# Attention-out's rounded weights elsewhere, ring place 4 loaded earlier, and the memory keys inside the expert steps

**Profile.** One profiled execution on the slowest core, in us unless ns is written; L12 is line 12 of the kernel. 1 busy time (PEld: TensorE's weight loads), 2 busy tenths in 40 slices (PEclk: granted clock), 3 DMA queues, 4 the chain that ended last, 5 costly groups with the idle time before them and its releaser, 6 DMA issues.

```text
span 1020.2 us, 14548 instructions
## 1 busy us (share of the span) xinstructions
PE 896.4 (88%) x6120; PEld 660.8 (65%) x6120; DVE 455.0 (45%) x816; ACT 377.9 (37%) x592; POOL 13.2 (1%) x18
## 2 busy tenths in 40 slices
PE   7999999999888767668577766999999999999997
PEld 7989989854346322214122221488999999999886
DVE  6899767501010010101001010188666579888842
ACT  5569684310010100001000000348655766566632
POOL 1002000000000000000000000000100000000000
PEclk9999999999899978879887797999999999999999
DMA  9857867999999999999999999972524255654541
GB/s 332 283 211 141 289 230 298 393 407 428 416 409 428 421 427 422 428 424 429 427 419 429 422 429 424 402 282 83 183 97 155 88 164 195 202 179 166 188 184 42
DMA packets 80606, 305.48 MB, mean 299 GB/s; under 512 B 4259, under 2 KB 31012, under 8 KB 64930
## 3 DMA queue, kind: packets, MB, share of 16 engines
q1 hardware_dynamic: 76640, 298.82, 74.3%
q0 software_dynamic: 2448, 4.72, 2.6%
q10 hardware_dynamic: 1458, 1.07, 0.3%
HBM read 303.03 MB, written 1.05 MB: 298 GB/s over the span
## 4 chain that ended last, share of the span: by engine, by line
PE 64%; DMA 28%; DVE 4%; ACT 2%; SPq 1%; issue 1%; PEldq 0%; ACTq 0%; DVEq 0%
PE bank L1455 11%; DMA ring<-in_w_down_e_dram 9%; DMA ring<-in_w_gate_e_dram 9%; DMA ring<-in_w_up_e_dram 8%; PE bank L1111 7%; PE bank L1473 6%; PE bank L836 4%; PE bank L1335 3%; PE bank L1350 3%; PE bank L800 3%; PE bank L734 3%; PE bank L1169 3%; DMA qvpr<-in_w_down_e_dram 2%; PE bank L1141 2%; PE bank L707 2%; PE bank L987 2%
## 5 line engine op out<-in xcount | busy, mean ns | idle before, releaser
L1111 PE MATMUL bank<-ring,big 128*32 128x512 f32 x768 | 164.6, 709 | 79.1 <-DMA ring<-in_w_up_e_dram 41.7
L1111 PEld LDWEIGHTS bank<-ring,big 128*32 128x32 f32 x768 | 38.7, 127 | 197.2 <-issue 90.7
L356 DVE TENSOR_TENSOR ring_parts<-ring,ring_parts 128x2048 fp32r<-128x2048 f32 (+1 forms) x54 | 118.9, 2247 | 30.1 <-ACT ring_parts L348 29.7
L348 ACT ACTIVATE ring_parts<-ring 128x2048 fp32r<-128x2048 f32 (+1 forms) x53 | 96.7, 1874 | 47.5 <-DMA ring<-in_w_down_dram 21.5
L1455 PE MATMUL bank<-mrg_parts,ring_parts 128*128 128x256 f32 x640 | 82.3, 281 | 0.0
L2381 DVE TENSOR_TENSOR xT<-bank,xT 128x512 f32<-128x512 f32 x32 | 22.1, 691 | 131.0 <-PE bank L1155 131.0
L1455 PEld LDWEIGHTS bank<-mrg_parts,ring_parts 128*128 128x128 f32 x640 | 78.5, 189 | 0.0
L2338 DVE TENSOR_TENSOR big<-big,const 128x128 f32<-128x128 f32 x14 | 3.5, 289 | 153.5 <-PE bank L1098 153.5
L1111 PE MATMUL bank<-hs,big 128*32 128x512 f32 x128 | 69.9, 701 | 0.0
L1111 PE MATMUL bank<-qvpr,big 128*32 128x512 f32 x112 | 62.9, 716 | 1.1 <-DMA qvpr<-in_w_gate_e_dram 1.1
L1703 ACT ACTIVATE big<-bank 128x512 f32<-128x512 f32 x16 | 9.6, 597 | 138.3 <-PE bank L1031 138.3
(11 more groups left out here) (458 smaller groups left out, 1658.4 us busy)
## 6 DMA issues: line engine op xcount, KB each, us to landing
ring<-in_w_up_e_dram SPq DMA_DIRECT2D x24, 2048.0 KB, 28.8
ring<-in_w_gate_e_dram SPq DMA_DIRECT2D x24, 2048.0 KB, 22.5
ring<-in_w_down_e_dram SPq DMA_DIRECT2D x17, 2048.0 KB, 20.9
ring<-in_w_in_dram SPq DMA_DIRECT2D x12, 2048.0 KB, 14.6
ring<-in_w_up_dram SPq DMA_DIRECT2D x22, 1024.0 KB, 6.7
ring<-in_w_down_e_dram SPq DMA_DIRECT2D x12, 1024.0 KB, 20.4
ring<-in_w_down_dram SPq DMA_DIRECT2D x5, 2048.0 KB, 8.0
ring<-in_w_out_dram SPq DMA_DIRECT2D x4, 2048.0 KB, 12.6
```

Of the source, the lines that this page charges most:

```text
L348: signal(act.activation(pairs[stage][u % 3][0][:, part], raws[stage][u % 3][:, part], ACT.Copy), stage + "_hi")
L356: signal(eng.tensor_tensor(lo[:, part], raws[stage][u % 3][:, part], hi[:, part].bitcast(F32), ALU.subtract), name)
L1111: mm = pe.matmul(bank[part][CAP * j:CAP * j + CAP, :], xeT[:, c, CAP * j:CAP * j + CAP], w[j][c], start=(c == 0), stop=(c == DC - 1))
```

**Old kernel.**

| what | value |
|---|---|
| time, median of 3 runs | 1022.42 us (1021.7 to 1023.98) |
| span of the profiled execution | 1020.2 us |
| TensorE busy | 896.4 us (88%) |
| VectorE busy | 455.0 us (45%) |
| ScalarE busy | 377.9 us (37%) |
| chain that ended last | PE 64%, DMA 28%, DVE 4%, ACT 2% |
| read from HBM | 303.03 MB |

**Reference program.**

```python
# first block
merged = (gates[:, :, 0] * jnp.matmul(conv_out, w_conv_out[l])
          + gates[:, :, 1] * jnp.matmul(attn_out, w_attn_out[l]))      # "ao" is the second product
x = x + jnp.matmul(merged, w_out[l])                                   # "wo"
h2 = rms_norm(x, ffn_norm_g[l])
x = x + hierarchical_moe(h2, ...)   # 32 experts: w_gate_e, w_up_e [1024 x 512], w_down_e [512 x 1024]
# second block
h = h + memory_cross_attention(rms_norm_2(h, g_xa[l]), rms_norm_2(mem, g_mem[l]), ...)

def memory_cross_attention(xn, memn, w_q, w_kv, w_o):
    q = (xn @ w_q).reshape(B, S, XA_HEADS, XA_HEAD_DIM)
    k, v = jnp.split(memn @ w_kv, 2, axis=-1)      # k: eight "key tiles" of 128 columns
    ...
```

**Modification.** Four things are moved.

1. Attention-out's rounded weights ("hi") no longer take ring place 4: they go to the first half of `hT` and to parts of `att`. Place 4 is given free behind the product "mu", and expert unit 4 of the first step is loaded there. ScalarE's second and third rounding move from between the gates to behind the copies "aT1".
2. The memory is loaded to `qko` (not `att`) and stays there, scaled; TensorE turns it in the first expert step, between the gate and the up products, and not between two tiles of attention-out. ScalarE's eight copies of it move along.
3. Key tiles 4 and 5 are multiplied in the second expert step between gate and up, tiles 6 and 7 behind the second step's values. Both pairs of weights are loaded into the tail of `const` (1 MB each): the first pair once unit 5 of the first step has been used, the second once the first has been multiplied. Before, the first pair was loaded there early (and the second half of unit 5 after it), the second pair to `big`.
4. The order of the loads of the first step changes.

```diff
-            for i, last in ((1, ("gt", 11)), (0, ("gt", 11)), (3, ("gt", 11)), (None, ("gt", 11)), (2, ("gt", 15))):
+            load_pre(1, ("gt", 11))
+            load_pre(0, ("gt", 11))
...
+            def load_keys(first):
+                sp.dma_start(keys_w, w_xkv[:, :, P * first:P * first + 256]).then_inc(S["keys_in"], 16)
+
             def first_turn():
+                load_spare(1)
+                load_pre(2, ("gt", 15))
+                load_unit(0, 4)
+                load_pre(3, ("gt", 11))
                 load_unit(0, 6)
                 load_unit(0, 1)
-                load_unit(0, 4)
-                sp.wait_ge(S["merged"], 8)
-                sp.dma_start(late_w, w_xkv[:, :, 768:1024]).then_inc(S["keys_in"], 16)
+                sp.wait_ge(S["mem_step"], 2)
                 for u in (8, 0, 2, 3):
                     load_unit(0, u)
...
-                sp.wait_ge(S["keys_read"], 1)
-                load_spare(1)
...
+                    if step:
+                        sp.wait_ge(S["keys_full"], 2)
+                    else:
+                        sp.wait_ge(S["spare_used"], 1)
+                    load_keys(4 + 2 * step)
                 s, turn = KEY_UNIT
...
             filled(mm, ("mu", 0))
             split_gates(3, (0,))
+            freed.append(used[4])
...
-                if ms[0] == 5:
-                    turned_memory()
...
-            freed += [used[1], used[4], used[QVP]]
+            freed += [used[1], used[QVP]]
...
             freed.append(used[HS])
-            keys_by_chunks(4, range(4))
             pe.wait_ge(S["member"], 2)
...
-            keys_by_chunks(4, range(4, 6))
...
             gather(range(4))
-            keys_by_chunks(4, range(6, 8))
...
                     if part and first and step == 0:
-                        for use in (("kx", 4), ("kx", 5), ("cnt", 0)):
-                            copied(pe, use)
-                        late_keys()
+                        copied(pe, ("cnt", 0))
+                        turned_memory()
+                    if part and first and step == 1:
+                        late_keys(1, 2)
...
                             gather(range(4, 8))
-                            keys_by_chunks(5, range(8))
                 if not last:
+                    if first and step == 0:
+                        pe.wait_ge(S["mem_out"], 8)
                     pe.wait_ge(S["pick_step"], n * 2 + 4)
...
             for half_turn in range(2):
                 expert_step(0, half_turn, True)
                 memory_values(half_turn)
+            late_keys(2, 2)
             memory_keys()
...
             gates(14, 1)
-            round_attn_out(1)
             gates(15, 1)
-            round_attn_out(2)
...
                 move(("aT1", h), sq[:, 512 * h:512 * h + KEPT_W], KEPT_W)
+            round_attn_out(1)
+            round_attn_out(2)
             act.dma_start(memtok, A["mem_2"][0].rearrange("(t p) d -> p t d", p=P)).then_inc(S["mem_in"], 16)
             for h in range(4):
                 move(("o1", h), qko[:, (8 + h) * T:(9 + h) * T], T)
```

More of the change, by code:

```diff
@@ L109, in psum_plan @@
     uses += some("gt", 8, 12) + [("mu", 0), ("gt", 12), ("var", 0)] + some("gt", 13, 16) + some("s1", 4, 8) + some("aT1", 0, 2) + some("co", 0, 4) + some("aT1", 2, 4) + some("o1", 0, 4)
-    uses += some("co", 4, 5) + some("on", 0, 2) + some("co", 5, 8) + some("ao", 0, 5) + some("mT", 0, 4) + some("ao", 5, 8) + [("rb", 0)] + some("wo", 0, 4) + some("rt", 0, 2) + some("wo", 4, 8)
-    uses += [("n2", 0)] + [None] * 3 + some("h2t", 0, 4) + some("kx", 4, 5)
-    uses += some("pos", 0, 2) + [("cnt", 0)] + some("kx", 5, 6)
+    uses += some("co", 4, 5) + some("on", 0, 2) + some("co", 5, 8) + some("ao", 0, 5) + [None] * 4 + some("ao", 5, 8) + [("rb", 0)] + some("wo", 0, 4) + some("rt", 0, 2) + some("wo", 4, 8)
+    uses += [("n2", 0)] + [None] * 3 + some("h2t", 0, 4) + [None]
+    uses += some("pos", 0, 2) + [("cnt", 0)] + [None]
     uses += [None] * (-len(uses) % 8)
@@ L228, in two_blocks_kernel @@
         names = """x_hi x_lo in_hi in_lo h1_hi h1_lo ff_hi ff_lo pair_used h_hi h_lo up_val act_hi act_lo ident_in const_in par_in x_in x2_in g1_in small_in n1_root n1_diag mem_in out_done dve_step act_step zeroed squares normed lam_in
-                   sq_sums qk_ready s_max s_exp a_ready conved conv_dev conv_z conv_sig mem_root n2_inv out_hi out_lo mrg_hi mrg_lo x_gain mix_sum mix_hi mix_lo post_hi post_lo s_inv conv_out attn_out merged
+                   sq_sums qk_ready s_max s_exp a_ready conved conv_dev conv_z conv_sig mem_step n2_inv out_hi out_lo mrg_hi mrg_lo x_gain mix_sum mix_hi mix_lo post_hi post_lo s_inv conv_out attn_out merged
                    logits g_exp member rounds picked pick_step hid_step swt_full rows_full swt rows gate_sig
                    hidden hid_full hidT y_out comb_full added pos_f ang trig rope rows_zero f_abs first_up
-                   keys_early keys_read keys_in keys_full keys_out spare_in half_used down_early value_early w_first_in xq_hi xq_lo xq_sum gate_hi xq_scale gate_lo pool_in down_half last_half last_sum last_root vx_full vx_out c_rows z_pool y_mix up_conv up_sig""".split()
+                   keys_in keys_full keys_out mem_out spare_in spare_used half_used down_early value_early w_first_in xq_hi xq_lo xq_sum gate_hi xq_scale gate_lo pool_in down_half last_half last_sum last_root vx_full vx_out c_rows z_pool y_mix up_conv up_sig""".split()
         S = {n: sem(n) for n in names}
@@ L453, in two_blocks_kernel @@
         attn_hi, attn_lo = parts["vtok"], parts["qko"][:, 8 * T:12 * T]
+        ao_hi = [parts["hT"][:, 0:1024], parts["hT"][:, 1024:2048], parts["att"][:, 2048:3072], parts["att"][:, 3072:4096]]
         OUT_READY = [{a: len(AO_PARTS) + len(OUT_HI[0]) * u + i + 1 for i, (a, _, _) in enumerate(OUT_HI[u])} for u in range(2)]
@@ L491, in expert_used @@
             eng.wait_ge(used[s], m * 3 + turn + 2)
-        LATE_KEYS = (6, 7)
-        memtok = att[:, 2048:4096].rearrange("p (t d) -> p t d", t=TT)
+        memtok = qko[:, 0:2048].rearrange("p (t d) -> p t d", t=TT)
+        MEM_BANKS = (2, 3, 5, 6)
         mem_sq, mem_r, n2_r = st[:, 76:78], st[:, 78:80], st[:, 80:82]
@@ L497, in two_blocks_kernel @@
         keys_w = spare[1].rearrange("p (k n) -> p k n", k=8)
-        late_w = big[:, 1536:3584].rearrange("p (k n) -> p k n", k=8)
         g_row = const[:, CAT["dil_mask"][0]:CAT["gain_space"][1]]
@@ L532, in _, with load_pre @@
                 sp.dma_start(u512(ring[PLAIN_AT[i]]), src).then_inc(plain_landed[i], 16)
-            for i, last in ((1, ("gt", 11)), (0, ("gt", 11)), (3, ("gt", 11)), (None, ("gt", 11)), (2, ("gt", 15))):
+            def load_pre(i, last):
                 arrive(sp, last)
-                if i is None:
-                    sp.dma_start(keys_w, w_xkv[:, :, 512:768]).then_inc(S["keys_early"], 16)
-                    continue
                 src, s = pre[i], PRE_AT[i]
@@ L732, in scores @@
                 b = begin(pe, use)
-                for at, n, lhsT, rhs, first, last in parts:
+                for i, (at, n, lhsT, rhs, first, last) in enumerate(parts):
                     mm = pe.matmul(b[:, at:at + n], lhsT, rhs, start=first, stop=last)
+                    if i < len(parts) - 1:
+                        tell(mm)
                 filled(mm, use)
@@ L906, in turned_memory @@
             def turned_memory():
[L908 to L928, removed]
+                pe.wait_ge(S["mem_step"], 6)
+                for i, at in enumerate(MEM_BANKS):
+                    for c in range(2):
+                        for t in range(TT):
+                            mm = pe.transpose(bank[at][:, c * T + t * P:][:, 0:P],
+                                              memtok[:, t, (2 * i + c) * P:(2 * i + c + 1) * P], ident)
+                    mm.then_inc(S["mem_step"], 1)
+            w_lo = u1024(ring_r[1])
             for ms in (range(4),) + tuple((m,) for m in range(4, 8)):
-                if ms[0] == 5:
-                    turned_memory()
-                for which, (w, x) in enumerate(((w_hi, attn_hi), (w_lo, attn_hi), (w_hi, attn_lo))):
+                for which, x in enumerate((attn_hi, attn_hi, attn_lo)):
                     for kk in range(4):
@@ L940, in _ @@
                             b = begin(pe, ("ao", m)) if (which, kk) == (0, 0) else bank[PLACE[("ao", m)][0]]
-                            mm = pe.matmul(b[:, 0:T], w[:, kk, P * m:P * m + P], x[:, kk * T:kk * T + T],
+                            w = w_lo[:, kk] if which == 1 else ao_hi[kk]
+                            mm = pe.matmul(b[:, 0:T], w[:, P * m:P * m + P], x[:, kk * T:kk * T + T],
                                            start=(which == 0 and kk == 0), stop=(which == 2 and kk == 3))
@@ L1018, in _ @@
                 scores(use, [(0, NE, C(a), mem[t], i == 0, i == len(terms) - 1) for i, (a, t) in enumerate(terms)])
-            keys_by_chunks(4, range(4, 6))
             GATHER_BANKS = (5, 6)
```

(70 more changed lines are left out.)

**Estimate beforehand.** Transfers were taken to bound the kernel from about 198 to about 655 us; -1.9 - 2.5 + 2.5 gave about -1.9 us, in part lost to two roundings: 1020.8 us predicted, range 1016.5 to 1025.0.

**Effect.** The edit cost 0.69% of the run time.

The changed kernel takes 1029.1 us (1028.27 to 1030.76), the kernel before 1021.89 us in the same comparison: a ratio of 1.0069 with a 95% interval of 1.0057 to 1.0080. It is slower by about 7 us.

A forecast was written before the change was run, and what follows sets the result against it.

The forecast's parts named there:

- attention-out shorter: In attention-out TensorE loses 1.9 us of transposes, moving the first gate half's end from 200.6 to about 199 us: -1.9 us.
- small gaps closed: In the first expert step TensorE loses 3.5 and 7.1 us of key products, closing small gaps: some -2.5 us.
- 1 MB of keys later: Key tiles 6 and 7 (1 MB) are loaded behind the second expert step, in the transfer-bound stretch: +2.5 us.
- 2 MB early are mostly turned into idle transfers: Expert unit loaded some 35 us before 158.7 us; the emptier queue mostly idles, since the next places come free no earlier.
- the partial loss that was named: In attention-out, two roundings ahead of ScalarE's copies of its output were to take back part of the -1.9 us.
- The key products around the routing are fillers: Around the routing, the small key products seemed to be fillers behind VectorE; nothing was counted for them.
- The other side: Attention-out stalls 2 us and key tiles 6 and 7 (7.1 us) hold the last key place: about 1025.5 us; slower 0.17.

**Why the prediction was wrong.**

A gain of 1.6 us was forecast; the kernel became 7 us slower (1.0069, 1.0057 to 1.0080). The main cause is the place of the product of key tiles 6 and 7, for which the forecast's sum had nothing. It was put behind the second expert step's values, 7.17 us on TensorE's path at a moment when the transfer queue lives on the places that TensorE gives back. The key place, which the third step's unit 7 takes, was loaded again at 332.5 us and not at 324.1 us, the third step's gate part gave its four places back at 341.4 us and not at 333.1 us, and from 330 to 345 us only 277 GB/s were moved and not 416: 4.9 us of the stream. Moving the products of key tiles 4 to 7 to where TensorE waits for weights, all work kept, brought the kernel from 1029.1 to 1025.2 us (1.0036, 1.0020 to 1.0051) and that window to 403 GB/s. Cutting the product of tiles 6 and 7 to an eighth in its late place brought the window to 393 GB/s, but the time only to 1027.76 us (1.0056, 1.0039 to 1.0073); in the profiled execution of that run a low clock ahead of the stream took 1.6 us back.

The forecast added -1.9 us (attention-out shorter), -2.5 us (small gaps closed) and +2.5 us (1 MB of keys later). The windows of the traces give +0.4 us from 200 to 205 us in place of the first, +0.3 us from 205 to 330 us in place of the second, +2.3 us for the third (7.5 us of hole from 180 to 200 us, less 5.2 us moved earlier), +4.9 us for the late product, and -0.7 us behind 345 us, together 7.2 us.

- *2 MB early are mostly turned into idle transfers.* Right. The stretch from 140 to 160 us, nearly idle before, took 2.5 MB more; from 180 to 200 us 3.2 MB were missing, since the next places came free no earlier. With this unit loaded at its old time the kernel took 1029.97 us, 0.9 us more in the median and within the intervals, where 2 MB are 4.9 us of the stream.
- *1.9 us of transposes leave attention-out, so the first gate half ends at about 199 us and not at 200.6 us.* This step failed: it ended at 200.74 us, and the loads behind attention-out were issued at 158.95 us and not at 158.67 us. The gain became a wait of 1.7 us. In the chain (start us, us, what) the transposes (L727) before, and the wait in their place after:

```profile
152.06 1.92 PE bank L727 x16
153.99 4.31 PE bank L941 x36
```

```profile
153.59 0.43 DVE big L2189
154.06 4.52 PE bank L938 x36
```

TensorE waits for VectorE to empty the bank that its next product is written to: the kernel's table of banks keeps the transposes' four entries unused, so attention-out's sixth output tile takes the bank of the second, as before. VectorE emptied that bank at 153.34 us before and at 154.02 us after; TensorE would have come to it at 152.06 us before, so with this table some 1.3 of the 1.9 us, an estimate, stood in a wait from the start. The other 0.7 us fit the partial loss that was named: with the two roundings ahead of them ScalarE's later steps start 0.5 us late (137.32 for 136.79 us). Neither the roundings nor the four places were put to a run of their own.

- *The key products around the routing are fillers, which cost and give nothing.* They stood in a wait, but taking them away did change the time. Without them TensorE waited 2.15 us for the routing on VectorE, the gather began 1.2 us earlier, but at a granted clock down to 0.55 it took 3.33 us, where it had taken 1.95 us; nothing was gained. In other runs the clock stayed at 0.50 through the first gate half (5.34 us for 3.57 us, with the late product cut to an eighth and its load left out). In one, with the key products moved into the steps, it was up again ahead of the gather, and the gate half ended at 199.28 us. Where the late product was cut and its load left out, eight products of constants that nobody reads, put around the routing, brought the time from 1026.17 to 1022.35 us; on the changed kernel they brought 1027.36 us for 1029.1 us, within the intervals.
- *A faster TensorE in the first step closes 2.5 us of gaps.* This step failed. TensorE did get faster (the loads of the second step's down units were issued at 254.2 us and not at 262.0 us), but from 205 to 330 us 417 GB/s were moved, before 418, at a DMA share of 1.01: there was nothing to close.
- *1 MB of keys more in the saturated stretch costs 2.5 us.* Right in size: 2.3 us by the windows above. With the key products moved and the constant products in, 0.28% stays (1.0028, 1.0012 to 1.0044), about 2.9 us; with the load and most of the product out and the constant products in, nothing (1.0003). That these bytes cost nothing where the queue runs dry is argued and not shown: with the load left out and the product in its late place, nothing was gained (1030.2 us), but a low clock ahead of the stream disturbed the profiled execution of that run.
- *The other side: the late key product holds the key place until the queue runs dry, 1025.5 us.* This was the mechanism, and it should have been in the sum. Its condition was not worked out. The forecast took the whole stretch from 198 to 655 us as bound by transfers; in the chain before the change TensorE is the path from 287.3 to 324.1 us, and the new product was put into this part. Before the change the load of unit 7 into the key place was issued at 324.1 us and landed at 337.2 us, the gate part's places were given back at 333.1 us: by these rows some 4 us of queue, an estimate, against 7.2 us of new work on the path. The four places of the gate part, which come free just as much later, were overlooked.

What stays open: the rest that is left with the products moved (1.0036) is put down to the 1 MB, but was not taken apart; and how much the low clock costs the changed kernel is not settled, since the 0.0010 of the constant products lies within the intervals. The roundings could not be put back alone, since their new places still hold attention weights at the old time.

**What to carry to other kernels.**

Where a stream of weights lives on the places that the compute engine gives back, look for the moment at which the queue is shortest, and work out there how much work fits between the arrival of the last unit and the next release: here some 4 us fitted, 7.17 us were put in, and the hole was 4.9 us. Bytes that are loaded earlier gave next to nothing here, because the places behind them came free no earlier. Before work is taken from an engine, see what the engine waits for next: 1.9 us of transposes turned into a wait of 1.7 us, and the key products around the routing into one of 2.15 us.

**What the runs showed of the hardware.**

TensorE's granted clock was low for a stretch near the routing, and where that stretch lay and how long it lasted differed between these kernels. Windows of 2 us (us, PE busy (x), PEclk, DMA share, GB/s) of the kernel before:

```profile
188.00:190.00 2.00, 2.00 (x12) 0.50 1.00 426
190.00:192.00 2.00, 2.00 (x9) 0.77 0.98 410
```

and of the changed kernel:

```profile
190.00:192.00 2.00, 0.56 (x5) 1.00 0.06 25
192.00:194.00 2.00, 1.86 (x11) 0.60 0.64 131
194.00:196.00 2.00, 2.00 (x12) 0.55 0.91 385
```

The timeline of the changed kernel (start us, us, engine, line, operation, out<-in, shape; in brackets the idle time before it and what ended it):

```profile
187.34 1.94 PE L734 MATMUL bank<-const,hs 128*128 128x128 f32 x16
191.44 1.49 PE L741 MATMUL bank<-big,const 128*128 128x32 f32 x10 [2.15 <-DVE big L2300]
193.07 3.33 PE L1026 MATMUL bank<-big,att 128*128 128x128 f32 x16
197.09 3.64 PE L1106 MATMUL bank<-ring,big 128*32 128x512 f32 x32 [0.69 <-ACT big L1687]
```

Before the change the clock was at 0.50, the lower of the two levels (1.2 of 2.4 GHz), from 188 to 190 us, while TensorE was busy all the time; the only wait shortly ahead of it was one of 0.61 us at 185 us. It was 1.00 again from 192 us on, and the gather (16 products from 194.24 us) took 1.95 us. In the changed kernel the clock fell behind the wait of 2.15 us, and the same 16 products (L1026) took 3.33 us at 0.60 and 0.55, that is mostly at the lower level. With the late product cut to an eighth and its load left out the clock was 0.50 from 188 to 200 us; with the key products moved into the steps it was 0.50 from 188 to 190 us and 1.00 from 192 us on. So a wait of 2 us was not needed for the fall. The loads behind the first gate half were issued late where the low stretch reached into it (203.37 us with the product cut and its load left out), and early where the clock was up by then (199.28 us with the products moved).

The Trainium skill, "TensorE: Matmul & The Clock Gate", section "Part 1: The HAM clock gate", says that the throttled state is the default and that activity releases it; the traces agree in that the clock came back to 1.00 while TensorE was at work, by 192 us before the change and by 196 us behind it.
